# Edge masks of windowed attention as paired 64-row matmuls, issued after both heads' scores

## The chip, the cores and the metric

The kernel runs on the eight NeuronCores of one Trainium2 chip. Each core has its own engines (TensorE for matmuls, VectorE, ScalarE, GpSimd, and SyncE, here SP, which issues most transfers) and its own on-chip memory. The sequence is split: each core takes 2048 of the 16384 tokens and a halo of 128 on either side, and no core waits for another. The metric is the time of the slowest core in microseconds (us).

## What is computed

One encoder layer with two groups of heads beside each other (lines cut and joined, names shortened):

```python
h = rmsnorm(x, pre_norm_g)
q, k, v, g_a, u_p, g_p = split(h @ w_in)          # 512, 128, 128, 512, 512, 512 columns
a = banded_attention(q, k, v, rel_bias, sink) * silu(g_a)
p = multiscale_pool(u_p, pool_w, pool_scale) * silu(g_p)
x = x + rmsnorm(concat(a, p) @ w_out, post_norm_g)
```

The attention has 8 query heads of 64 and 2 key/value heads. A block of 128 queries looks at its own 128 keys and those of the blocks on both sides, 384 in all:

```python
s = q_block @ k_window.T / 8
valid = (abs(rel) <= 128) & (key_pos >= 0) & (key_pos < S)
s = where(valid, s + bias, -1e30)
m = maximum(max(s), sink); p = exp(s - m)
o = (p / (sum(p) + exp(sink - m))) @ v_window
```

The part of `valid` that depends on rel alone is in the bias table. The part on key_pos matters only at the two ends of the sequence, that is for the first 128 keys of the first core and the last 128 of the last.

## The kernel before

Each core works through 18 token blocks of 128 (16 of its own, 2 of halo), in four segments of 512 tokens. Weights stay on the chip in bf16; the x blocks are read, normalized, transposed on TensorE (L524) and kept as hT. From hT come k, v, q, the gates ga and gp, and the pool input u (L535, L544, L556, L568; L578 is the small matmul group `uh`, 16 tokens ahead of the first segment).

The order of all work is written out by hand in one text of steps, and every engine goes through the same text and issues its own part of each step. In it `qk.b.c` is pair c of query block b: two heads, g = 0 and g = 1, of the two key/value heads. Their scores need only 64 rows of the array, and the operands of g = 0 lie on partitions 0 to 63, those of g = 1 on 64 to 127. L596 computes a head's 128 x 384 scores into its own bank of sS; a wait on `dve_sc` holds it back until VectorE has read that head's scores of the pair before. L793 on VectorE adds the bias, takes the maximum and writes sc; L730 on ScalarE makes the exponentials. Then the probabilities are transposed, for blocks 0 to 2 and 15 by TensorE (`pt`, L606, copied by VectorE at L800), for the others by a transposing transfer (`dt`, L466 on SP). `pv` (L619) multiplies them with v, `on` (L811, L816) divides, `ot` (L627) transposes the result, L823 multiplies the gate in, and `oh` (L652) is the output projection, whose result goes through L736, L877, L879, L842 and L974 or L805 to the store. `oh`, `pt`, `ot`, the projections and `post` (L637) share five banks, and a step that takes a bank waits until it was read.

In blocks 0 and 15 every core adds the mask by one more matmul per head (L599): a row of ones as the weights, and mneg, a row of 0 or -1e30, as the moving operand, onto 128 of the 384 columns. On the six inner cores the mask is all zeros and the matmul is done all the same, since one program runs everywhere. mneg is made by GpSimd (L893) from mrow1, which ScalarE's queue loads at the start (L663) as one of five small transfers. L684 on the same queue writes the bias table to DRAM, that SP reads it back with skew (L439, L440) once the write has landed, and that SP's queue is in order, with x blocks (L426) and w_in blocks (L417) behind it. L867 (GpSimd) and L689 (ScalarE) cast w_in to bf16.

Block 0 falls in the first segment, whose order around it reads:

```
qk.0.0 xs.9 q.1.0
qk.0.1 cast.6 q.1.1 pt.0.0
qk.0.2 q.1.2 pv.0.0 cast.7 cast.8 cast.9 xt.9 pt.0.1
qk.0.3 q.1.3 pt.0.2 pv.0.1
qk.1.0 uh u.0.0
```

and block 15 in the last:

```
qk.15.0 on.13 oh.11.1 oh.12.0 sr.12
qk.15.1 ot.13 oh.12.1 of.11 sr.13 pv.14.0
qk.15.2 pt.15.0 on.14 pv.14.1 rs.12 sr.14 st.11 st.12 pv.14.2 oh.13.0 pv.14.3 pt.15.1 st.13
qk.15.3 pv.15.0 ot.14 of.12 oh.13.1 pt.15.2 oi.14.0 oh.14.0 pv.15.1 pt.15.3 of.13 ...
```

Of the kernel before, what the change touches and what calls it, by code (L numbers as in the profile page):

```python
# [7 lines left out]
F32 = mybir.dt.float32  # L8
BF16 = mybir.dt.bfloat16
# [8 lines left out]
EXT = TOK_CORE + 256  # L18
# [23 lines left out]
def keys_end(i):  # L42

    return 4 * i + 2 if i else 4
# [249 lines left out]
def build_nc():  # L294
    nc = bass.Bass("TRN2", target_bir_lowering=False)
    sig = {n: nc.alloc_semaphore(n) for n in SEMS}

    def din(name, shape):
        return nc.dram_tensor(name, list(shape), F32, kind="ExternalInput").ap()

    x_ext = din("x_ext", [EXT, D])
    kmask_row_d = din("kmask_row", [EXT])
    gpre_d = din("gpre", [128, 8])
    w_in_d = din("w_in", [D, D_IN])
    relb_d = din("rel_bias", [32, 8])
# [9 lines left out]
    def sb(name, shape, dt):  # L315
        return nc.alloc_sbuf_tensor("sb_" + name, list(shape), dt)
# [5 lines left out]
    B = sb("B", [128, 8, 385], F32)  # L322
    gpost = sb("gpost", [128, D], F32)
    ident = sb("ident", [128, 128], BF16)
    ones1 = sb("ones1", [1, 128], BF16)
    mneg = sb("mneg", [1, 2, 128], BF16)
    mrow1 = sb("mrow1", [1, 2, 128], F32)
    gpre = sb("gpre", [128, 8], F32)
    ps = sb("ps", [128, 4], F32)
    sinkb = sb("sinkb", [128, 8], F32)  # L330
# [38 lines left out]
    sS = nc.alloc_psum_tensor("sS", [128, 2, 512], F32)  # L369
# [126 lines left out]
    def pe_program():  # L496
        pe = nc.tensor
# [19 lines left out]
        for tok in ORDER:  # L517
            kind = tok[0]
            if kind == "xt":
# [3 lines left out]
                for dk in range(8):  # L523
                    m = pe.transpose(out=bank_b(tok)[:, dk, :], in_=xb[:, e % 2, dk * 128:(dk + 1) * 128], identity=ident[:])  # L524
                m.then_inc(sig["pe_group"], 1)
            elif kind == "k":
# [4 lines left out]
                for off, col, m_ in ht_pieces(c0, n):  # L531
                    for dk in range(8):
                        if i == 0 and dk % 4 == 0:
                            wait_job(dk // 4)
                        m = pe.matmul(bank(tok)[:, off:off + m_], lhsT=Win_b[:, dk, 512:640], rhs=hT[:, dk, col:col + m_], start=(dk == 0), stop=(dk == 7))  # L535
                m.then_inc(sig["pe_group"], 1)
            elif kind == "v":
# [3 lines left out]
                for li in range(ne):  # L541
                    col = (e0 + li) % RING_HT * 128
                    for dk in range(8):
                        m = pe.matmul(bank(tok)[:, li * 128:(li + 1) * 128], lhsT=hT[:, dk, col:col + 128], rhs=Win_b[:, dk, 640:768],  # L544
                                      start=(dk == 0), stop=(dk == 7))
                m.then_inc(sig["pe_group"], 1)
            elif kind == "qj":
# [6 lines left out]
                for c in range(4):  # L554
                    for dk in (2 * j, 2 * j + 1):
                        m = pe.matmul(bank(("q", 0, c)), lhsT=Win_b[:, dk, c * 128:(c + 1) * 128], rhs=hT[:, dk, 128:640], start=(dk == 0), stop=(dk == 7))  # L556
                    if j == 3:
                        m.then_inc(sig["pe_group"], 1)
            elif kind in ("q", "ga", "gp", "u") and tok[:2] != ("q", 0):
# [6 lines left out]
                for off, col, m_ in ht_pieces(c0, 512):  # L566
                    for dk in range(8):
                        m = pe.matmul(bank(tok)[:, off:off + m_], lhsT=Win_b[:, dk, wcol:wcol + 128], rhs=hT[:, dk, col:col + m_], start=(dk == 0), stop=(dk == 7))  # L568
# [12 lines left out]
            elif kind == "qk":  # L581
                b, c = tok[1:]
# [6 lines left out]
                    pe.wait_ge(sig["act_q"], 4 * s + c + 1)  # L589
                if c == 0:  # L590
                    pe.wait_ge(sig["act_k"], 1 + min(k for k in range(5) if keys_end(k) >= b + 3))
                for g in range(2):
                    if n > 1:
                        pe.wait_ge(sig["dve_sc"], 2 * (n - 2) + g + 1)
                    edge = {0: 0, 15: 1}.get(b)
                    m = pe.matmul(sS[:, g, 1 - g:385 - g], lhsT=qT[s % 2][64 * g:64 * g + 64, c, (b % 4) * 128:(b % 4 + 1) * 128],  # L596
                                  rhs=kT[64 * g:64 * g + 64, b * 128:b * 128 + 384], start=True, stop=(edge is None))
                    if edge is not None:
                        m = pe.matmul(sS[:, g, 1 - g + 256 * edge:129 - g + 256 * edge], lhsT=ones1[:, :], rhs=mneg[:, edge, :], start=False, stop=True)  # L599
                    m.then_inc(sig["pe_group"], 1)  # L600
            elif kind == "pt":
                n = PAIR_NO[tok[1:]]
                pe.wait_ge(sig["act_exp"], 2 * n)
# [18 lines left out]
            elif kind == "ot":  # L622
                b = tok[1]
# [33 lines left out]
    def act_program():  # L657
# [2 lines left out]
        act.dma_start(out=relb[:], in_=relb_d[:, :]).then_inc(sig["ld_e"], 16)  # L660
        act.dma_start(out=ohs, in_=onehot_d[:, :]).then_inc(sig["ld_e"], 16)
        act.dma_start(out=sinkb[:], in_=bass.AP(sink_d.tensor, 0, [[0, 128], [1, 8]])).then_inc(sig["ld_sink"], 16)
        act.dma_start(out=mrow1[:], in_=bass.AP(kmask_row_d.tensor, 0, [[0, 1], [EXT - 128, 2], [1, 128]])).then_inc(sig["ld_sink"], 16)  # L663
        act.wait_ge(sig["pool_small"], 1)
        act.activation(out=junk[:, 0:1], in_=nhalf[:], func=AF.Square).then_inc(sig["act_warm"], 1)
        junk_prev = ("act_warm", 1)
# [373 lines left out]
```

## Time and profile before

| | |
|---|---|
| time, median of 3 runs | 286.25 us (285.58 to 286.65) |
| profiled execution, slowest core (core 0) | 286.8 us, its span and its own time |
| spans of the eight cores | 282.4 to 286.8 us |
| TensorE matmuls busy, core 0 | 253.8 us, 88% |
| weight loads | 140.3 us, 49% |
| VectorE | 183.1 us, 64% |
| ScalarE | 175.7 us, 61% |
| GpSimd | 147.9 us, 52% |
| DMA | 52.24 MB, mean 182 GB/s |

The page describes the slowest core. Times in its timeline are from the start of that core's span. A busy TensorE isn't TensorE at its peak, because matmuls are pipelined and their listed durations overlap: what one costs is seen in the distance from its start to the next start. PE is TensorE, PEld its weight loads, DVE is VectorE, ACT ScalarE, POOL GpSimd, SPq and ACTq the transfers issued by SP and ScalarE. What is in brackets behind a row is the idle time of the engine before it and what ended that.

### The profile page before, as it was taken

How to read it: one execution, taken by the hardware profiler on the slowest of the kernel's cores; microseconds unless marked ns; L12 is line 12 of the kernel's file. 1: busy time of each engine (PE TensorE's matmuls, PEld its weight loads, DVE VectorE, ACT ScalarE, POOL GpSimd, SP SyncE). 2: the span in 40 equal slices, each digit the busy share in tenths (PEclk: the TensorE clock that was granted, in tenths of full speed). 3: DMA queues.
4: the chain of work that ended last, by engine and by line, in shares of the span. 5: the costliest groups of instructions: out<-in, count | busy, mean ns of one | idle time of the engine just before them, and what ended most of it. 6: DMA issues, size and time to landing. Idle time of an engine off the chain costs nothing.

```text
span 286.8 us, 7477 instructions; the slowest of 8 cores (282.4 to 286.8 us)
## 1 busy us (share of the span) xinstructions
PE 253.8 (88%) x1994; PEld 140.3 (49%) x2024; DVE 183.1 (64%) x450; ACT 175.7 (61%) x453; POOL 147.9 (52%) x202
## 2 busy tenths in 40 slices
PE   0687959999999899999999999999989899999970
PEld 0375444644565444456466765744434444445520
DVE  0241156566778668776765569777783878877753
ACT  3545647888665657767677586856664676675400
POOL 2353232579854787384366377232467437145462
PEclk9999999999999999999999999999999999999976
DMA  6799799959863979858946978576926596945051
GB/s 187 208 268 331 198 267 275 318 182 289 247 229 46 185 192 194 199 124 222 249 68 183 214 143 174 146 140 143 207 46 69 100 310 129 215 122 174 2 219 73
DMA packets 55083, 52.24 MB, mean 182 GB/s; under 512 B 40538, under 2 KB 43100, under 8 KB 55044
## 3 DMA queue, kind: packets, MB, share of 16 engines
q1 hardware_dynamic: 54208, 51.65, 72.6%
q10 hardware_dynamic: 836, 0.12, 0.7%
q8 instruction: 18, 0.29, 0.4%
q14 instruction: 21, 0.17, 0.3%
HBM read 33.92 MB, written 8.40 MB: 148 GB/s over the span
## 4 chain that ended last, share of the span: by engine, by line
PE 69%; DMA 9%; issue 8%; DVE 6%; POOL 2%; ACT 2%; SPq 2%; DVEq 0%; ACTq 0%; POOLq 0%
PE ring L568 27%; PE ring L652 16%; PE sS L596 5%; PE ring L524 4%; DMA y<-sb_os 3%; PE ob L619 3%; DMA sb_PT<-sb_P 3%; PE ring L535 3%; PE ring L544 3%; DMA sb_upT<-onehot 2%; PE ring L556 2%; PE ring L606 2%; ACT sb_P L730 1%; DVE sb_xb L752 1%; DVE sb_os L842 1%
## 5 line engine op out<-in xcount | busy, mean ns | idle before, releaser
L568 PE MATMUL ring<-sb_hT,sb_Win_b 128*128 128x512 bf16 (+4 forms) x597 | 111.1, 334 | 1.4 <-DVE sb_nm L793 0.6
L730 ACT ACTIVATE sb_P<-sb_sc,sb_nm 128x385 bf16<-128x385 f32 x128 | 77.9, 609 | 43.1 <-DVE sb_nm L793 37.5
L793 DVE CUSTOM_DVE_ANT_0 sb_sc<-sS,sb_B 128x385 f32<-128x385 f32 x128 | 66.5, 555 | 27.1 <-PE sS L596 22.0
L568 PEld LDWEIGHTS ring<-sb_hT,sb_Win_b 128*128 128x128 bf16 x608 | 52.2, 98 | 46.1 <-issue 3.8
L652 PE MATMUL ring<-sb_Wout_b,sb_G 128*128 128x512 bf16 x242 | 59.0, 386 | 3.7 <-issue 1.2
L974 POOL TENSOR_TENSOR sb_os<-sb_os,sb_slots 128x1024 f32<-128x1024 f32 (+1 forms) x16 | 35.4, 2219 | 14.5 <-DVE sb_os L842 14.5
L652 PEld LDWEIGHTS ring<-sb_Wout_b,sb_G 128*128 128x128 bf16 x256 | 23.9, 99 | 29.2 <-issue 6.0
L877 POOL TENSOR_SCALAR sb_r<-sb_ms 128x1 f32<-128x1 f32 x16 | 4.8, 299 | 52.9 <-ACT sb_junk L736 52.7
L736 ACT ACTIVATE sb_junk<-ring 128x512 bf16<-128x512 f32 x32 | 18.8, 588 | 15.7 <-PE ring L652 14.4
L842 DVE SCALAR_TENSOR_TENSOR sb_os<-ring,sb_rstd,sb_gpost 128x512 f32<-128x512 f32 x32 | 22.5, 744 | 8.3 <-POOL sb_rstd L879 6.7
L941 POOL TENSOR_TENSOR sb_ta<-sb_upT 128x527 f32<-128x527 f32 x16 | 17.0, 1063 | 18.2 <-ACT sb_upT L717 9.2
L709 ACT ACTIVATE sb_tt<-ring 128x512 f32<-128x512 f32 x32 | 18.6, 586 | 11.6 <-PE ring L568 8.4
L596 PE MATMUL sS<-sb_kT,sb_qT 64*128 64x384 bf16 x128 | 24.6, 332 | 1.0 <-DVE sb_nm L793 0.8
L759 DVE COPY sb_hT<-ring 128x1024 bf16<-128x1024 bf16 x18 | 12.4, 689 | 20.3 <-PE ring L524 20.3
L730 ACT ACTIVATION_READ_ACCUMULATOR sb_P<-sb_sc,sb_nm 128x1 f32 x128 | 23.9, 187 | 0.0
L769 DVE SCALAR_TENSOR_TENSOR sb_G<-sb_tt,ring 128x512 bf16<-128x512 f32 x32 | 21.4, 681 | 2.0 <-ACT sb_tt L709 1.9
L673 ACT ACTIVATE sb_junk<-sb_slots 128x1024 bf16<-128x1024 f32 x18 | 19.0, 1056 | 4.7 <-DMA sb_slots<-x_ext 3.7
L619 PE MATMUL ob<-sb_v,sb_PT 128*128 128x64 bf16 x384 | 19.8, 193 | 1.3 <-DMA sb_PT<-sb_P 1.3
L619 PEld LDWEIGHTS ob<-sb_v,sb_PT 128*128 128x128 bf16 x384 | 16.4, 98 | 9.3 <-issue 4.1
L816 DVE TENSOR_TENSOR sb_onorm<-ob,sb_rden 128x512 bf16<-128x512 f32 x16 | 11.1, 692 | 12.7 <-PE ob L619 9.7
L524 PE MATMUL ring<-sb_ident,sb_xb 128*128 128x128 bf16 x144 | 12.7, 239 | 4.6 <-DVE sb_xb L752 4.6
L871 POOL TENSOR_SCALAR sb_r<-sb_ms 128x1 f32<-128x1 f32 x18 | 4.4, 246 | 21.5 <-ACT sb_junk L673 20.8
(86 smaller groups left out, 314.5 us busy)
## 6 DMA issues: line engine op xcount, KB each, us to landing
sb_slots<-x_ext SPq DMA_DIRECT2D x34, 512.0 KB, 5.8
y<-sb_os SPq DMA_DIRECT2D x14, 512.0 KB, 5.3
sb_slots<-w_in SPq DMA_DIRECT2D x8, 512.0 KB, 10.8
sb_slots<-w_out SPq DMA_DIRECT2D x8, 512.0 KB, 6.2
sb_Wout_b<-w_in SPq DMA_DIRECT2D x4, 512.0 KB, 16.8
sb_G<-w_in SPq DMA_DIRECT2D x4, 512.0 KB, 19.0
sb_B<-tab_scr SPq DMA_DIRECT2D x4, 384.0 KB, 19.5
sb_os<-w_in SPq DMA_DIRECT2D x2, 512.0 KB, 12.7
```

The source lines that it names most:

```text
L524: m = pe.transpose(out=bank_b(tok)[:, dk, :], in_=xb[:, e % 2, dk * 128:(dk + 1) * 128], identity=ident[:])
L568: m = pe.matmul(bank(tok)[:, off:off + m_], lhsT=Win_b[:, dk, wcol:wcol + 128], rhs=hT[:, dk, col:col + m_], start=(dk == 0), stop=(dk == 7))
L596: m = pe.matmul(sS[:, g, 1 - g:385 - g], lhsT=qT[s % 2][64 * g:64 * g + 64, c, (b % 4) * 128:(b % 4 + 1) * 128], rhs=kT[64 * g:64 * g + 64 ...
L619: m = pe.matmul(ob[:, h * 64:(h + 1) * 64], lhsT=PT[:, (n - 1) % NPT, 3 * g + j, :], rhs=v[:, b + j, 64 * g:64 * g + 64], start=(j == 0), ...
L652: m = pe.matmul(bank(tok), lhsT=lhs, rhs=Wout_b[:, ek, half * 512:(half + 1) * 512], start=(ek == 0), stop=(ek == 7))
L673: act.activation(out=junk[:], in_=slot(("xs", e)), func=AF.Square, scale=1.0 / 32.0, accum_out=ms[:, e:e + 1]).then_inc(sig["act_sq"], 1)
L730: act.activation(out=P[:, (n - 1) % 3, 31 + 385 * g:416 + 385 * g], in_=sc[:, g, :], func=AF.Exp, bias=nm[:, g:g + 1], scale=-1.0, accum_o ...
L736: act.activation(out=junk[:, 0:512], in_=bank(tok), func=AF.Square, scale=1.0 / 32.0, accum_out=ms2[:, t, half:half + 1]).then_inc(sig["ac ...
L769: dve.scalar_tensor_tensor(out=G[s % 2][:, c + (4 if which == "gp" else 0), :], in0=tt[:, (n - 1) % 2, :], scalar=1.0, in1=bank(tok[1:]), ...
L793: dve.tensor_tensor_reduce(out=sc[:, g, :], in0=sS[:, g, 0:385], in1=B[:, 4 * g + c, ::-1], scale=-1.0, scalar=3e38, op0=ALU.add, op1=ALU. ...
L842: dve.scalar_tensor_tensor(out=os_[:, t % 2, cols], in0=bank(("oh", t, half)), scalar=rstd2[:, t:t + 1], in1=gpost[:, cols], op0=ALU.mult, ...
L974: pool.tensor_tensor(out=os_[:, t % 2, 0:n], in0=os_[:, t % 2, 0:n], in1=slot(tok)[:, 0:n], op=ALU.add).then_inc(sig["pool_res"], 1)
```

## The change

The two edge masks of a pair are computed with weights and moving operand of 64 rows each, on the half of the array that the head's scores use, in place of one row for both. For this ones1, mneg and mrow1 get 128 partitions. The host hands over a new input, kmask_ends, of 128 x 2 x 128 floats: ones, except for rows 0 and 64, which hold the key mask of the first and the last 128 keys. Since mneg = (mask - 1) x 1e30, the rows of ones give zeros, and the sum over the 64 rows is the same as before. The load of mrow1 moves to this input, in the same place of ScalarE's queue. On TensorE the order within an edge pair becomes scores of g = 0, scores of g = 1, mask of g = 0, mask of g = 1; before each mask followed its scores. The signals to VectorE stand on the masks as before. Pairs of blocks 1 to 14 are as they were.

```diff
     kmask_row_d = din("kmask_row", [EXT])
+    kmask_ends_d = din("kmask_ends", [128, 2, 128])
...
-    ones1 = sb("ones1", [1, 128], BF16)
-    mneg = sb("mneg", [1, 2, 128], BF16)
-    mrow1 = sb("mrow1", [1, 2, 128], F32)
+    ones1 = sb("ones1", [128, 128], BF16)
+    mneg = sb("mneg", [128, 2, 128], BF16)
+    mrow1 = sb("mrow1", [128, 2, 128], F32)
...
+                edge = {0: 0, 15: 1}.get(b)
                 for g in range(2):
                     if n > 1:
                         pe.wait_ge(sig["dve_sc"], 2 * (n - 2) + g + 1)
-                    edge = {0: 0, 15: 1}.get(b)
                     m = pe.matmul(sS[:, g, 1 - g:385 - g], lhsT=qT[s % 2][64 * g:64 * g + 64, c, (b % 4) * 128:(b % 4 + 1) * 128],
                                   rhs=kT[64 * g:64 * g + 64, b * 128:b * 128 + 384], start=True, stop=(edge is None))
-                    if edge is not None:
-                        m = pe.matmul(sS[:, g, 1 - g + 256 * edge:129 - g + 256 * edge], lhsT=ones1[:, :], rhs=mneg[:, edge, :], start=False, stop=True)
-                    m.then_inc(sig["pe_group"], 1)
+                    if edge is None:
+                        m.then_inc(sig["pe_group"], 1)
+                if edge is not None:
+                    for g in range(2):
+                        pe.matmul(sS[:, g, 1 - g + 256 * edge:129 - g + 256 * edge], lhsT=ones1[64 * g:64 * g + 64, :], rhs=mneg[64 * g:64 * g + 64, edge, :],
+                                  start=False, stop=True).then_inc(sig["pe_group"], 1)
...
-        act.dma_start(out=mrow1[:], in_=bass.AP(kmask_row_d.tensor, 0, [[0, 1], [EXT - 128, 2], [1, 128]])).then_inc(sig["ld_sink"], 16)
+        act.dma_start(out=mrow1[:], in_=kmask_ends_d[:, :, :]).then_inc(sig["ld_sink"], 16)
...
+        ends = np.ones((128, 2, 128), np.float32)
+        ends[[0, 64], 0] = km[:128]
+        ends[[0, 64], 1] = km[EXT - 128:]
+        m["kmask_ends"] = ends
```

## Rows read from the trace of the kernel before

**Rows 1.** Head of the page; span and mean granted TensorE clock of core 3.

```profile
span 286.8 us, 7477 instructions; the slowest of 8 cores (282.4 to 286.8 us)
core 3: 286.4 us, clock 0.985
```

**Rows 2.** Stretches, core 3: length, busy PE, PEld, DVE, ACT, POOL; clock, DMA share, GB/s.

```profile
20.00:30.00 10.00, 7.69 (x85) 5.28 (x85) 2.12 (x3) 2.65 (x5) 2.18 (x4) 1.00 0.99 202
55.00:90.00 35.00, 35.00 (x304) 18.75 (x300) 24.10 (x63) 26.08 (x62) 25.74 (x42) 1.00 0.70 236
252.00:270.00 18.00, 17.99 (x149) 9.53 (x148) 14.13 (x39) 11.53 (x36) 7.34 (x11) 1.00 0.40 122
```

**Rows 3.** Chain that ended last, core 3, start us, length us, what.

```profile
14.11 19.64 DMA sb_slots<-x_ext
```

**Rows 4.** Groups by line and form, core 0: count, busy us, mean ns, idle before.

```profile
L599 PE MATMUL sS<-sb_mneg,sb_ones 1*128 1x128 bf16 x16 | 3.6, 225 | 0.0
```

**Rows 5.** Timeline of TensorE, core 3, pair 0.1 and behind: start us, length us, engine, line.

```profile
49.19 0.33 PE L596 MATMUL sS<-sb_kT,sb_qT 64*128 64x384 bf16 x1
49.45 0.23 PE L599 MATMUL sS<-sb_mneg,sb_ones 1*128 1x128 bf16 x1
49.61 0.33 PE L596 MATMUL sS<-sb_kT,sb_qT 64*128 64x384 bf16 x1
49.88 0.23 PE L599 MATMUL sS<-sb_mneg,sb_ones 1*128 1x128 bf16 x1
50.03 1.90 PE L568 MATMUL ring<-sb_hT,sb_Win_b 128*128 128x512 bf16 x8
51.77 0.50 PE L606 MATMUL ring<-sb_ident,sb_P 128*128 128x128 bf16 x6
```

**Rows 6.** Timeline of TensorE, core 3, a pair without mask, then uh.

```profile
59.03 0.34 PE L596 MATMUL sS<-sb_kT,sb_qT 64*128 64x384 bf16 x2
59.30 0.96 PE L578 MATMUL ring<-sb_hT,sb_Win_b 128*128 128x16 bf16 x32
```

**Rows 7.** Timeline of core 3 around pair 0.0.

```profile
46.42 0.69 DVE L759 COPY sb_hT<-ring 128x1024 bf16<-128x1024 bf16 x1 [0.96 <-PE ring L524]
47.37 1.89 PE L568 MATMUL ring<-sb_hT,sb_Win_b 128*128 128x512 bf16 x8 [0.20 <-DVE sb_hT L759]
```

**Rows 8.** Timeline of GpSimd, core 3, last cast of the u columns.

```profile
56.61 0.69 POOL L867 TENSOR_SCALAR sb_Win_b<-sb_G,sb_gpre 128x512 bf16<-128x512 f32 x1 [0.66 <-DMA sb_G<-w_in]
```

**Rows 9.** Timeline of core 0: last u cast, uh, and a later wait.

```profile
54.37 0.69 POOL L867 TENSOR_SCALAR sb_Win_b<-sb_G,sb_gpre 128x512 bf16<-128x512 f32 x1 [1.77 <-DMA sb_G<-w_in]
55.64 0.96 PE L578 MATMUL ring<-sb_hT,sb_Win_b 128*128 128x16 bf16 x32
...
100.81 0.34 PE L619 MATMUL ob<-sb_v,sb_PT 128*128 128x64 bf16 x6 [1.33 <-DMA sb_PT<-sb_P]
```

**Rows 10.** DMA issues, core 0: the load of mrow1.

```profile
sb_mrow<-kmask_row ACTq DMA_DIRECT2D x1, 1.0 KB
```

**Rows 11.** Timeline of TensorE and VectorE, core 3, block 15.

```profile
253.69 0.56 DVE L793 CUSTOM_DVE_ANT_0 sb_sc<-sS,sb_B 128x385 f32<-128x385 f32 x1
253.92 0.32 PE L596 MATMUL sS<-sb_kT,sb_qT 64*128 64x384 bf16 x1
254.40 0.32 PE L596 MATMUL sS<-sb_kT,sb_qT 64*128 64x384 bf16 x1
257.91 0.69 DVE L816 TENSOR_TENSOR sb_onorm<-ob,sb_rden 128x512 bf16<-128x512 f32 x1 [0.61 <-DVE sb_rden L811]
259.22 0.40 PE L627 MATMUL ring<-sb_ident,sb_onorm 128*128 128x128 bf16 x4
265.84 0.55 DVE L800 COPY sb_PT<-ring 128x768 bf16<-128x768 bf16 x1
266.57 1.89 PE L652 MATMUL ring<-sb_Wout_b,sb_G 128*128 128x512 bf16 x8
```

**Rows 12.** Timeline of SP's queue, core 3: first read of the bias table.

```profile
20.14 2.32 SPq L439 DMA_DIRECT2D sb_B<-tab_scr  x1
```

## The prediction

> **What bounds the kernel now.** First I read the page's head and the table of the cores [rows 1], because the metric is the slowest of eight. They run from 282.4 to 286.8 us. The profiled execution's own time is its longest span, 286.8 us on core 0, 0.2% over the median of the three runs, 286.25 us. Sums are made on a core's own span and the difference is carried over to the median.
>
> Second, the stretches of core 3, a slow core [rows 2]. From 20 to 30 us the DMA engines are busy 0.99 of the time and TensorE only 7.69 of 10 us: transfers set the pace of the start. From 55 to 90 us TensorE is busy all 35.00 us, and in 252 to 270 us it is busy 17.99 of 18. So after the start this core follows TensorE: time taken off its queue in block 0 comes off the end, if nothing else is late. In the table of its start chain the piece that holds everything up is one x block, awaited for 19.64 us until 33.75 [rows 3].
>
> Third, the matmuls. The mask costs 16 matmuls of 225 ns, one for each of 8 pairs' two heads (4 pairs in block 0, 4 in block 15) [rows 4]. Their busy time, 3.6 us, is not what they cost: the starts tell more.
>
> **The change, part by part.**
>
> *One edge pair on TensorE.* In pair 0.1 the scores of head 0 start at 49.19, its mask at 49.45, the second scores at 49.61, the second mask at 49.88 and the next work at 50.03 [rows 5]: 0.84 us, all in single file. A pair without a mask, both score matmuls on their halves, starts at 59.03 and the next work at 59.30 [rows 6]: 0.27 us for both. The new order is both scores as in rows 6, then both masks. I take one mask step (50.03 - 49.88 = 0.15) for the two together, because they stand on the two halves just as the two scores do: 0.27 + 0.15 = 0.42, a saving of 0.42 us.
> Bounds: if the masks go one after the other, 0.27 + 0.30 = 0.57 and the saving is 0.27. If nothing waits for the scores to drain, the columns alone count: eight matmuls of 512 columns take 51.77 - 50.03 = 1.74 us [rows 5], 0.22 each, so 384 + 128 columns cost 0.22 and the saving is 0.62. I stay at 0.42, since in every row a different small matmul behind the scores waits the 0.27.
> The mask's weights go to the same rows of the array as the scores just before them. The Trainium skill ("TensorE: Matmul & The Clock Gate", Part 3, The mechanism) says that a weight load overlaps a running matmul only when it is for other row groups. By that rule the upper end falls away and 0.42 stays; without it the saving could be the 0.62 of the columns. No row of this kernel has two different matmuls in a row on one half, so the trace doesn't decide it.
>
> *Block 0.* Pair 0.0 gives nothing. The work behind it, q.1.0, waits for hT of block 8, whose copy is 46.42 + 0.69 = 47.11, and starts at 47.37 [rows 7]; finishing the pair earlier only lengthens that wait. Pairs 0.1 to 0.3 stand in an unbroken TensorE queue: 3 x 0.42 = 1.26 us. The moved step, head 0's mask behind head 1's scores, doesn't delay VectorE: the mask still starts 0.27 after the scores of head 0.
> What is late next is the halo of u_p (L578), which needs the last u columns of w_in cast. On core 3 GpSimd's last such cast starts on landing at 56.61 and ends at 57.30; L578 starts at 59.30 [rows 6, 8]. There is room for 2.0 us, so 1.26 fits. On core 0 the cast ends at 54.37 + 0.69 = 55.06 and L578 starts at 55.64 [rows 9]: room for 0.58 only.
>
> *The larger transfer.* mrow1 was 1.0 KB [rows 10]. It becomes 128 x 256 floats, 131 KB, still on ScalarE's queue at the start, ahead of the bias table's way through DRAM. Its issue hides beside SP's first loads. Its bytes don't hide on core 3: at the 202 GB/s of 20 to 30 us [rows 2] they cost 0.65 us. The lower end is zero, if they go in gaps of the first microseconds; the upper is twice 0.65, 1.3, if its 1 KB pieces cost double. I take 0.55, a little of it in gaps. The Trainium skill ("Trainium Kernel Development and Optimization", Key Constraints) says that queues issued from different engines share the same 16 DMA engines and interleave; that is the reason to charge it at all, and by it the charge is 0.65 where the engines are full. Rows 2 agree as far as they go, with 0.99 busy.
> The memset of ones1, the one GpSimd operation for mneg and the enlarged tiles act on at most 256 elements per partition, as mneg's did before. I put them at nothing, since GpSimd does them ahead of block 0 beside the projections; if that cover were gone, each would cost at most the 0.69 us of L867's 512 elements [rows 8].
>
> *Block 15.* Here the waits eat pairs. In pair 15.0 head 1's scores wait for VectorE, whose read of the pair before runs 253.69 + 0.56 = 254.25; head 0 starts at 253.92 and head 1 only at 254.40 [rows 11]. Head 0's mask now goes behind that wait. TensorE leaves the pair at about the same time, saving 0; VectorE has another pair of steps (L831, L842) to do before it reads this one, so it isn't hurt.
> Pair 15.1: ot.13 (L627) starts at 259.22 and could go 0.42 earlier, but its input is L816 at 257.91 + 0.69 = 258.60 [rows 11]. With the handover from VectorE to TensorE of rows 7, 47.37 - 47.11 = 0.26, it starts at 258.86: 0.36 saved. Pair 15.2: a full 0.42 more, 0.78 in all; then pv.14.3, the division after it and the copy L800 at 265.84 move by 0.78 [rows 11]. Pair 15.3 saves nothing on top: oh.13.1 at 266.57 needs the bank that this copy (265.84 + 0.55 = 266.39) frees, 0.18 after it, so it moves with VectorE, by 0.78. From there to the end it is one chain (L606, L800, L842, L816, L627, L652), so 0.78 reaches the end. With the bounds of a pair it is 2 x 0.27 = 0.54 to 0.36 + 0.62 = 0.98.
>
> *The sum.* A core like 3: + 0.55 - 1.26 - 0.78 = -1.5 us. A core like 0: the later w_in eats the block-0 part (0.58 of room, less 0.55), leaving -0.8. Core 0 was slow for another reason: TensorE waited 1.33 us for a transposing transfer at 100.81 [rows 9], and later transfers again. Such waits hit a core by chance and are not touched. The slowest core is sometimes of one kind, sometimes of the other; between -0.8 and -1.5 I take -1.05 from the median: 286.25 - 1.05 = **285.2 us**.
>
> **The rivals.**
> *A, the early saving reaches the end in full.* The 131 KB fall into gaps and the cores like 3 set the maximum: -1.26 - 0.78 = -2.0 us, 284.2 us. With the upper end of a pair (3 x 0.62 + 0.98) it is -2.8, 283.4. For it: TensorE is busy 35.00 of 35 us. Against it: the 0.99 of DMA.
> *B, the masks don't overlap* and the change doesn't do what it says: 0.27 per pair, 0.55 - 3 x 0.27 - 0.54 = -0.8 on cores like 3, -0.5 on cores like 0: 285.6 us.
> *C, slower: the transfer at the start.* The table's write (L684) stands behind the 131 KB in ScalarE's queue, and SP can't issue L439 at 20.14 before it has landed; behind L439 stand x blocks and the last four w_in blocks on SP's queue [rows 12]. If this and the bytes together delay the start by more than the 2.04 us saved on cores like 3 (or 0.58 + 0.78 = 1.36 on cores like 0), the kernel gets slower; a delay of 3.5 us gives 286.25 + 3.5 - 2.04 = 287.7 us. Against it: at 202 GB/s the 131 KB have long passed before 20.14, as the mask's transfer is among the first five on its queue.
>
> **How the numbers follow.** The forecast, within about 0.5 us of 285.2, has 0.5; A 0.27; B 0.15; C 0.08. The range reaches from A's 283.6 to 286.9, which takes in B and a mild C. What a measurement can tell from no change is about 0.5%, 1.43 us, so faster means under 284.8. That is nearly all of A and a fifth of the forecast: 0.37. Slower means over 287.7: about half of C, 0.04, and 0.01 for chance. The rest, 0.58, is within 0.5%.
>
> **What would show it.** In the profile after: the two scores and two masks of pair 0.1 starting within some 0.27 us and the next work 0.42 after the first (0.57 for B, 0.22 for the upper end). L578 on a core like 3 about 0.7 us earlier, with the first pair about 0.55 later. Pair 15.0 still 0.8 long with its hole between the heads; L627 of ot.13 right behind L816. DMA bytes up by 0.13 MB. The forecast is wrong if the x block that ended at 33.75 lands over 1 us later, if L578 waits for casts on all cores, or if TensorE's granted clock, 0.985 of the full 2.4 GHz in the mean of core 3 [rows 1], falls over a longer stretch.

## The result and the profile after

The kernel after takes 285.64 us in the median, the kernel before 286.56 us in the same measurement, 0.92 us more. The ratio of the two is 0.9953, with a 95% interval of 0.9935 to 0.9971: 0.47% faster, or 286.56 x 0.0047 = 1.3 us. No change, a ratio of 1, lies outside the interval, but the gain is under the bound of 0.5% that the prediction took. The ratios here, and the means over the cores in the experiments, leave out the few executions in which some cores ran in a slower state of the chip; the medians don't. The forecast of 285.2 us was 0.4 us too low, and its range holds the time.

The profiled execution of the kernel after took 286.09 us, and its longest span is 284.9 us, so 1.2 us lie around the span. The head of the page and the table of its cores, which answer to [rows 1]:

```profile
span 284.9 us, 7477 instructions; the slowest of 8 cores (280.0 to 284.9 us)
PE 250.2 (88%) x1994; PEld 138.6 (49%) x2024; DVE 182.8 (64%) x450; ACT 175.5 (62%) x453; POOL 148.2 (52%) x202
DMA packets 55223, 52.37 MB, mean 184 GB/s; under 512 B 40552, under 2 KB 43240, under 8 KB 55184
```

```profile
core 0: 284.9 us, clock 0.990
...
core 3: 283.3 us, clock 0.996
core 4: 280.0 us, clock 0.996
```

The bytes grew by the forecast 0.13 MB. The mask matmuls, by line and form on core 0, against [rows 4]:

```profile
L603 PE MATMUL sS<-sb_mneg,sb_ones 64*128 64x128 bf16 x16 | 1.9, 217 | 0.0
```

One of them still takes 217 ns (225 before), but the group is busy 1.9 us in place of 3.6, because the two of a pair now run at the same time. What a pair costs is seen in the starts. Pair 0.1 on TensorE, core 3 (start, length), against [rows 5]:

```profile
47.89 0.34 PE L597 MATMUL sS<-sb_kT,sb_qT 64*128 64x384 bf16 x2
48.06 0.22 PE L603 MATMUL sS<-sb_mneg,sb_ones 64*128 64x128 bf16 x2
48.22 1.90 PE L569 MATMUL ring<-sb_hT,sb_Win_b 128*128 128x512 bf16 x8
```

Scores, masks and the start of the next work: 48.22 - 47.89 = 0.33 us, against 0.84 before and 0.42 forecast. The masks follow the scores after 0.17 us, where the prediction took 0.27. The saving is 846 - 324 = 522 ns by the unrounded starts, about 0.10 more than forecast.

Behind pair 0.0 the next work waits for hT as it did before, now for 0.72 us in place of 0.20 [rows 7]:

```profile
46.07 1.89 PE L569 MATMUL ring<-sb_hT,sb_Win_b 128*128 128x512 bf16 x8 [0.72 <-DVE sb_hT L763]
```

On core 0 the pool's halo is late next, as the prediction feared: L579 waits 1.05 us for the last u cast, and that waited for its w_in block ([rows 9] before):

```profile
54.82 0.69 POOL L871 TENSOR_SCALAR sb_Win_b<-sb_G,sb_gpre 128x512 bf16<-128x512 f32 x1 [1.76 <-DMA sb_G<-w_in]
...
55.82 0.94 PE L579 MATMUL ring<-sb_hT,sb_Win_b 128*128 128x16 bf16 x32 [1.05 <-POOL sb_Win_b L871]
```

Block 15 on core 3, against [rows 11]:

```profile
251.80 0.32 PE L597 MATMUL sS<-sb_kT,sb_qT 64*128 64x384 bf16 x1
...
252.28 0.32 PE L597 MATMUL sS<-sb_kT,sb_qT 64*128 64x384 bf16 x1 [0.16 <-DVE sb_nm L797]
...
252.28 0.37 PE L603 MATMUL sS<-sb_mneg,sb_ones 64*128 64x128 bf16 x2
...
252.58 3.63 PE L656 MATMUL ring<-sb_Wout_b,sb_G 128*128 128x512 bf16 x16
...
255.79 0.69 DVE L820 TENSOR_TENSOR sb_onorm<-ob,sb_rden 128x512 bf16<-128x512 f32 x1 [0.61 <-DVE sb_rden L815]
...
256.73 0.38 PE L631 MATMUL ring<-sb_ident,sb_onorm 128*128 128x128 bf16 x4 [0.20 <-DVE sb_onorm L820]
...
262.82 0.55 DVE L804 COPY sb_PT<-ring 128x768 bf16<-128x768 bf16 x1
...
263.51 1.89 PE L656 MATMUL ring<-sb_Wout_b,sb_G 128*128 128x512 bf16 x8
```

The hole between the two heads of pair 15.0 is still there, 0.48 us from scores to scores. The transposes of ot.13 (L631) start 256.73 - 251.80 = 4.93 us behind the pair's first scores, before 259.22 - 253.92 = 5.30: 0.37 earlier, and they now wait for L820, as forecast (0.36). oh.13.1 starts 263.51 - 251.80 = 11.71 us behind them, before 12.65: 0.94 earlier, forecast 0.78.

To see where the time went on all cores, each profile was cut at three starts: first scores of pair 0.1, `uh`, first scores of pair 15.0. In us, from the starts in the traces ("excess" is what a core needs over the least):

```
                          before                  after
pair 0.1 to uh            10.11 on all 8 cores    8.54 on 5; 8.62, 8.96, 9.66 (core 0)
uh to pair 15.0, least    194.63                  194.64
  its excess, by core     0.0 to 2.4              0.0 to 1.3
pair 15.0 to the end      32.38 to 32.43 on 4     31.45 to 31.49 on 6
  with a clock stretch    33.94 to 34.24 on 4     33.12 and 33.18 on 2
span, mean of the cores   284.7                   282.0
```

Block 0 gives 1.57 us (3 x 0.52) where no cast is late, the middle hands all of it on, and block 15 gives 0.94. That is 2.5 us on an undisturbed core, before the price of the larger transfer, which falls ahead of these stretches. The measured gain is 1.3. The experiments ask what the pair's saving consists of, what the transfer takes back, and why the rest is not seen.

The "clock stretch" is 3.41 us in which TensorE is granted 1.2 GHz in place of 2.4, inside the last projections. Stretches of the kernel after (length, busy PE, PEld, DVE, ACT, POOL, clock, DMA share, GB/s), two of core 0 and the second of them on core 3:

```profile
268.00:272.00 4.00, 2.43 (x24) 1.31 (x22) 2.94 (x6) 0.99 (x4) 2.88 (x4) 1.00 0.32 131
272.00:276.00 4.00, 3.48 (x8) 1.31 (x10) 3.21 (x4) 0.00 (x0) 3.25 (x2) 0.57 0.28 112
```

```profile
272.00:276.00 4.00, 3.48 (x16) 1.50 (x16) 3.18 (x4) 0.69 (x2) 3.26 (x2) 1.00 0.28 111
```

With 0.57 of the clock, core 0 does 8 matmuls where core 3 does 16. TensorE's part of the tail has gaps there (on core 0 it was busy 2.43 of the 4.00 us ahead, first row). A core with such a stretch ends some 1.5 to 1.8 us later (the row "with a clock stretch"); some cores of each of these two profiles have it, others don't.

### The profile page after: what moved, and what is told of

The parts are those of the page before. It is cut to its first block, busy times and chain, and to the rows that moved or that the text cites. A ratio compares the mean times of both kernels' runs of the same rounds, so it can differ in the third digit from the quotient of the medians.

```text
span 284.9 us, 7477 instructions; the slowest of 8 cores (280.0 to 284.9 us)
## 1 busy us (share of the span) xinstructions
PE 250.2 (88%) x1994; PEld 138.6 (49%) x2024; DVE 182.8 (64%) x450; ACT 175.5 (62%) x453; POOL 148.2 (52%) x202
## 4 chain that ended last, share of the span: by engine, by line
PE 62%; SPq 13%; DMA 10%; issue 6%; DVE 4%; POOL 3%; ACT 2%; DVEq 0%; POOLq 0%; ACTq 0%
PE ring L569 28%; PE ring L656 17%; DMA sb_G<-w_in 6%; SPq L418 6%; PE sS L597 5%; SPq L427 4%; DMA y<-sb_os 3%; PE ob L623 3%; PE ring L545 2%; PE ring L536 2%; PE ring L610 2%; PE ring L631 1%; SPq L440 1%; DVE sb_os L846 1%; PE ring L525 1%
## 5 line engine op out<-in xcount | busy, mean ns | idle before, releaser
L881 POOL TENSOR_SCALAR sb_r<-sb_ms 128x1 f32<-128x1 f32 x16 | 4.8, 299 | 51.7 <-ACT sb_junk L740 51.5
L597 PE MATMUL sS<-sb_kT,sb_qT 64*128 64x384 bf16 x128 | 22.2, 333 | 1.1 <-DVE sb_nm L797 1.0
L820 DVE TENSOR_TENSOR sb_onorm<-ob,sb_rden 128x512 bf16<-128x512 f32 x16 | 11.1, 692 | 12.4 <-PE ob L623 9.4
L875 POOL TENSOR_SCALAR sb_r<-sb_ms 128x1 f32<-128x1 f32 x18 | 5.5, 303 | 21.2 <-ACT sb_junk L677 20.6
```

## The experiments

No kernel leaves work out. s_all_old and s_all_new add matmuls whose mask is zero; s_big_alone and s_big_x4 load 0.13 and 0.52 MB of which one row is read. Ratios are to the kernel before, measured beside it, with 95% intervals. The last number is what the mean span of the eight cores changed by, in us, with its 95% bound: it tells what a typical core gained, where the ratio tells what the slowest did.

```
s_order      0.9958  0.9931 to 0.9985   new order, masks of one row            -1.0 +- 0.3
s_rows       0.9961  0.9933 to 0.9990   masks of 64 rows, old order            -1.7 +- 0.4
s_all_old    1.0989  1.0959 to 1.1018   old form in all 64 pairs              +29.1 +- 0.6
s_all_new    1.0108  1.0067 to 1.0149   new form in all 64 pairs               +1.7 +- 0.4
s_small      0.9932  0.9905 to 0.9958   after, with 2 KB loaded                -2.5 +- 0.4
s_big_alone  1.0021  1.0001 to 1.0040   before, with the 131 KB load           +0.2 +- 0.3
s_big_x4     1.0054  1.0022 to 1.0086   before, with four such loads           +0.9 +- 0.5
s_late       0.9943  0.9912 to 0.9974   after, load some 14 us later           -2.3 +- 0.4
s_blk0       0.9976  0.9947 to 1.0005   s_small, new form in block 0 alone     -0.8 +- 0.3
s_blk15      1.0001  0.9970 to 1.0032   s_small, new form in block 15 alone    +0.1 +- 0.3
s_after2     0.9953  0.9915 to 0.9991   the kernel after once more             -1.9 +- 0.4
s_best       0.9925  0.9897 to 0.9953   s_small with the old order             -2.3 +- 0.3
```

### What the pair's saving consists of

**s_order**: the new order with the masks of one row, and the small load of before.

```diff
-                    if edge is not None:
-                        m = pe.matmul(sS[...], lhsT=ones1[:, :], rhs=mneg[:, edge, :], start=False, stop=True)
-                    m.then_inc(sig["pe_group"], 1)
+                    if edge is None:
+                        m.then_inc(sig["pe_group"], 1)
+                if edge is not None:
+                    for g in range(2):
+                        pe.matmul(sS[...], lhsT=ones1[:, :], rhs=mneg[:, edge, :], ...).then_inc(sig["pe_group"], 1)
```

> The kernel before with the new order alone: both heads' scores, then both masks, each mask still from one row (both at partition 0), and the 1 KB load. Theory 1 (the gap of 0.27 us behind scores is a change of the array's shape, 64 rows to one, and each such change costs about 0.1 us): scores to masks 0.27, the masks one behind the other some 0.06 to 0.1 apart, then 0.15: a pair costs about 0.5 us, and the time is 0.4 to 0.6% under before. Theory 2 (the masks must wait for the scores' columns whatever their shape and the gain comes from two halves working at once): 0.27 + 0.15 + 0.15 = 0.57 us, 0.3 to 0.4% under before.

Measured: 0.9958, as the first theory had it. A pair of block 0, core 3, on TensorE, and its weight loads:

```profile
49.40 0.34 PE L596 MATMUL sS<-sb_kT,sb_qT 64*128 64x384 bf16 x2
49.67 0.28 PE L602 MATMUL sS<-sb_mneg,sb_ones 1*128 1x128 bf16 x2
49.88 0.82 PE L568 MATMUL ring<-sb_hT,sb_Win_b 128*128 128x512 bf16 x3
```

```profile
49.40 0.10 PEld L596 LDWEIGHTS sS<-sb_kT,sb_qT 64*128 64x128 bf16 x2
49.67 0.11 PEld L602 LDWEIGHTS sS<-sb_mneg,sb_ones 1*128 1x128 bf16 x2 [0.17 <-issue]
```

The pair takes 49.88 - 49.40 = 0.48 us: with masks of one row the order is worth 0.84 - 0.48 = 0.36. The masks still come 0.27 behind the scores, and their weights are loaded only at 49.67: the 0.27 belongs to the step from an operand of 64 rows to one of 1 row.

**s_rows**: masks of 64 rows on their halves, in the order of before (scores 0, mask 0, scores 1, mask 1), with the 131 KB load. The diff is against the kernel after.

```diff
                 for g in range(2):
...
+                    if edge is not None:
+                        m = pe.matmul(sS[...], lhsT=ones1[64 * g:64 * g + 64, :], rhs=mneg[64 * g:64 * g + 64, edge, :], start=False, stop=True)
+                    m.then_inc(sig["pe_group"], 1)
-                if edge is not None:
-                    for g in range(2):
-                        pe.matmul(...).then_inc(sig["pe_group"], 1)
```

> The kernel after with the masks on 64 rows of both halves but in the old order: scores 0, mask 0, scores 1, mask 1 (and the 131 KB load). Theory 1: without a change of shape mask 0 starts 0.17 behind scores 0, scores 1 go at once on the other half, mask 1 0.17 behind them: 0.17 + 0.02 + 0.17 + 0.15, about 0.5 us per pair. Theory 2 (order makes the gain): 0.27 + 0.15 + 0.27 + 0.15 = 0.84 as before, and with the transfer the time is 0 to 0.3% above before.

Measured: 0.9961, within the scatter of the kernel after, and a pair shorter than either theory had it. A pair of block 0, core 3, matmuls and then weight loads:

```profile
48.35 0.34 PE L597 MATMUL sS<-sb_kT,sb_qT 64*128 64x384 bf16 x2
48.53 0.22 PE L600 MATMUL sS<-sb_mneg,sb_ones 64*128 64x128 bf16 x2
48.68 1.90 PE L569 MATMUL ring<-sb_hT,sb_Win_b 128*128 128x512 bf16 x8
```

```profile
48.35 0.10 PEld L597 LDWEIGHTS sS<-sb_kT,sb_qT 64*128 64x128 bf16 x2
48.37 0.10 PEld L600 LDWEIGHTS sS<-sb_mneg,sb_ones 64*128 64x128 bf16 x2
```

The pair takes 48.68 - 48.35 = 0.33 us, the same as with the new order. The second head's scores start within 0.01 us of the first's, although mask 0 stands ahead of them in the program, and both masks come behind. So with 64-row masks the order is worth nothing (0.33 us in both); the rows are what counts. The masks' weights are loaded from 0.02 us after the start of the scores, while the scores stream through the same rows of the array.

The starts within one pair 0.1 of core 3, in ns from its first scores, put side by side:

```
          scores      mask weights  masks        next work
before    0, 423      261, 684      266, 688     846
s_order   0, 4        265, 280      270, 335     483
s_rows    0, 7        11, 18        173, 180     328
after     0, 3        10, 14        172, 175     324
```

The two numbers are those of the two heads. Behind 384 columns the mask starts after 172 ns when it has the scores' 64 rows, and after 266 ns when it has 1. The difference, about 0.10 us, is what the change of shape costs.

The same price explains the whole table, and the 0.15 us behind the last mask, which the prediction took as given. Eight matmuls of 512 columns take 1.74 us [rows 5], so 384 columns take 0.163 us and 128 take 0.054. The kernel before runs two scores and two masks in single file and changes the rows four times (64 to 1, 1 to 64, 64 to 1, 1 to the 128 of the next work): 0.846 - 2 x (0.163 + 0.054) = 0.412, or 0.103 for each change. s_order runs one of the scores beside the other and changes twice: 0.483 - 0.163 - 2 x 0.054 = 0.212, or 0.106 each. The kernel after runs both scores side by side, and both masks, and changes once, from the masks to the next work: 0.324 - 0.163 - 0.054 = 0.107. A pair without mask does too: 0.27 - 0.163 = 0.107 [rows 6]. So of the 0.52 us that a pair saves some 0.31 are three changes of rows, and 0.21 is the second head beside the first. This is worked out from 1, 64 and 128 rows, the only ones that occur here.

**s_all_old and s_all_new**: the old form and the new one in all 64 pairs, with a mask of zeros in blocks 1 to 14. That makes 56 more masked pairs. The first is built on the kernel before, the second on the kernel after.

```diff
+    mzero = sb("mzero", [128, 1, 128], BF16)          # 1 row in s_all_old
...
-                edge = {0: 0, 15: 1}.get(b)
+                edge = {0: 0, 15: 1}.get(b, 2)
+                mk = mzero if edge == 2 else mneg
```

> The kernel before with a mask in all 64 pairs (a row of zeros in blocks 1 to 14), in the old form. A pair without mask costs 0.27 us and one with it 0.84, so TensorE gets 56 x 0.57 = 32 us more work. If it is the bound from block 0 to the end, the time rises by 25 to 32 us (9 to 11%); what is missing to 32 is idle time of TensorE that the masks fill.

> The kernel after with a mask in all 64 pairs (zeros in blocks 1 to 14), in the new form. By the after trace a masked pair costs 0.32 us, so 56 x 0.05 = 3 us more than after (1% above it, 0.5% above before). By the 0.42 us of the prediction it would be 56 x 0.15 = 8.4 us (2.5% above before). The difference to the all-old kernel is 56 x 0.52 = 29 us plus the 8 edge pairs' share, if a pair's saving is carried in full; 24 us by the 0.42.

Measured: 1.0989 for the old form, 28.4 us over before, as expected; 1.0108 for the new one, 3.1 us over before, twice the 0.5% that was expected. The traces, in which the changes around block 15 and the start can be cut off, give from the first scores to those of pair 15.0 in the mean of the cores: before 208.09, s_all_old 236.89, after 206.73, s_all_new 209.23. That is 28.80 / 56 = 0.51 us per old mask pair (0.84 - 0.27 = 0.57 by the starts) and 2.50 / 56 = 0.045 us per new one (0.33 - 0.27 = 0.06). In the middle of the kernel, core 3 of s_all_new and, below it, of s_all_old:

```profile
121.88 0.34 PE L599 MATMUL sS<-sb_kT,sb_qT 64*128 64x384 bf16 x2
122.05 0.22 PE L605 MATMUL sS<-sb_mzero,sb_ones 64*128 64x128 bf16 x2
122.20 1.90 PE L658 MATMUL ring<-sb_Wout_b,sb_G 128*128 128x512 bf16 x8
```

```profile
122.51 0.33 PE L598 MATMUL sS<-sb_kT,sb_qT 64*128 64x384 bf16 x1
122.78 0.23 PE L601 MATMUL sS<-sb_mzero,sb_ones 1*128 1x128 bf16 x1
122.93 0.33 PE L598 MATMUL sS<-sb_kT,sb_qT 64*128 64x384 bf16 x1
123.20 0.23 PE L601 MATMUL sS<-sb_mzero,sb_ones 1*128 1x128 bf16 x1
123.36 0.82 PE L654 MATMUL ring<-sb_Wout_b,sb_G 128*128 128x512 bf16 x3
```

This settles the price of a pair on TensorE, away from what surrounds blocks 0 and 15. It isn't all that s_all_new pays: by the ratios it is 3.1 + 1.3 = 4.4 us over the kernel after, and only 2.50 of that lie ahead of block 15. Behind it its least tail is 32.40 us against 31.45, 0.95 more, since on all eight cores TensorE waits 0.72 to 0.91 us there for a transposing transfer, which no other of these kernels does. On core 3:

```profile
263.41 0.33 PE L625 MATMUL ob<-sb_v,sb_PT 128*128 128x64 bf16 x6 [0.72 <-DMA sb_PT<-sb_P]
```

In the mean of the cores s_all_new is 1.7 + 1.9 = 3.6 us over the kernel after, close to 2.50 + 0.95; the intervals are too wide to say more of the 4.4.

### What the transfer takes back

**s_small**: the kernel after, with the mask's row read twice from the old input, 1 KB each into rows 0 and 64, and the ones in the other rows set by GpSimd.

```diff
-        act.dma_start(out=mrow1[:], in_=kmask_ends_d[:, :, :]).then_inc(sig["ld_sink"], 16)
+        act.wait_ge(sig["pool_mneg"], 2)
+        act.dma_start(out=mrow1[0:1, :, :], in_=bass.AP(kmask_row_d.tensor, 0, ...)).then_inc(sig["ld_sink"], 16)
+        act.dma_start(out=mrow1[64:65, :, :], in_=bass.AP(kmask_row_d.tensor, 0, ...)).then_inc(sig["ld_sink"], 16)
...
+        pool.memset(mrow1[:], 1.0).then_inc(sig["pool_mneg"], 1)
```

> The kernel after, but mrow1 gets only its two rows 0 and 64 by two transfers of 1 KB each; the other rows are set to one by GpSimd. If the 131 KB at the start cost about 0.55 us of the end (the prediction's term), this is 0.3 to 0.7 us faster than the kernel after, 0.6 to 0.8% under the kernel before, and the first edge pair on a typical core is about half a microsecond earlier. If the transfer is hidden, it is as fast as the kernel after (0.4 to 0.5% under before). If the transfer is what keeps the slowest core up (rival C), it gains over 1 us on the kernel after.

**s_big_alone**: the kernel before, with nothing changed but the load, 131 KB in place of 1 KB. **s_big_x4**: the same and three more such loads into a buffer not yet in use, 0.52 MB in all.

```diff
-    mrow1 = sb("mrow1", [1, 2, 128], F32)
+    mrow1 = sb("mrow1", [128, 2, 128], F32)
...
-        act.dma_start(out=mrow1[:], in_=bass.AP(kmask_row_d.tensor, 0, ...)).then_inc(sig["ld_sink"], 16)
+        act.dma_start(out=mrow1[:], in_=kmask_ends_d[:, :, :]).then_inc(sig["ld_sink"], 16)
+        act.dma_start(out=sc[...], in_=kmask_ends_d[:, :, :]).then_inc(sig["ld_sink"], 16)   # s_big_x4 alone, three times
```

> The matmuls of the kernel before, with the 131 KB transfer of the kernel after in place of the 1 KB one (row 0 is used). By the prediction's term it is 0 to 0.65 us slower than before (0 to 0.25%); if the transfer is hidden 0; by rival C over 1.3 us slower. The edge pairs cost 0.84 us each as before.

> As the run before it, with the same 131 KB loaded four times one behind the other (three of them into sc, which isn't used yet), 0.52 MB in all. If bytes at the start are paid at some 202 GB/s, the first edge pair and the end are about 1.5 to 2.6 us later than before (0.5 to 0.9%). If they fall into gaps, under 0.5 us. If the queue position matters (the table's write behind them), more than bytes alone, over 3 us.

**s_late**: the kernel after, with the 131 KB issued some 14 us into the kernel.

> The kernel after, with the 131 KB load issued behind the three small loads of step xq.3, at about 14 us, in place of the start. Same bytes, but behind the one-hot load and the table's write on ScalarE's queue. If only bytes count, it equals the kernel after. If the place at the start delays the one-hot load, the first TensorE matmul (L499's) comes 0.3 us or more earlier than in the kernel after and the first scores too, and the time is 0.2 to 0.5 us less. The mask is used at some 43 us, so nothing waits for it.

Measured: s_small 0.9932, s_big_alone 1.0021, s_big_x4 1.0054, s_late 0.9943. The matmul part without the load is -0.68%, the load without the matmul part +0.21% (0.6 us), and their sum, -0.47%, is what the kernel after shows. Three more such loads cost (0.54 - 0.21)% of 286.9 = 0.95 us, 0.3 us each. All intervals are some 0.2 to 0.3% wide to either side, so the agreement of the sum is closer than they warrant. That four loads cost something is shown; one alone costs between 0.0 and 1.1 us by its interval, and 0.2 +- 0.3 us in the mean of the cores. One place where the price of the four can go is seen in s_big_x4. GpSimd and TensorE, core 3, last u cast and `uh`:

```profile
57.98 0.69 POOL L871 TENSOR_SCALAR sb_Win_b<-sb_G,sb_gpre 128x512 bf16<-128x512 f32 x1 [0.90 <-DMA sb_G<-w_in]
...
58.98 0.94 PE L579 MATMUL ring<-sb_hT,sb_Win_b 128*128 128x16 bf16 x32 [1.12 <-POOL sb_Win_b L871]
```

In the kernel before no core waited here; with four loads the stretch from pair 0.1 to `uh` was 10.77, 11.30 and 11.72 us on three cores in place of 10.11, because w_in landed later (GpSimd's last u cast ended at 55.1 us in the mean of the cores, against 52.1 before). A late w_in isn't the load's alone, though: in the profile of s_blk0 below, with the 2 KB, one core took 11.52 us to `uh`, with 1.80 of waiting for the cast. Moving the load (s_late) gave 0.1% less than the kernel after, which can't be told from nothing, nor from the whole price of the load: whether it matters where these bytes stand stays open.

### The two blocks apart

**s_blk0** and **s_blk15**: s_small with the new form in block 0 alone, or in block 15 alone, and one-row masks in the old order in the other.

```diff
+                half = b == 0                         # b == 15 in s_blk15
...
+                    if edge is not None and not half:
+                        m = pe.matmul(sS[...], lhsT=ones1[0:1, :], rhs=mneg[0:1, edge, :], start=False, stop=True)
...
-                if edge is not None:
+                if half:
```

> Small load, new form in block 0 alone; block 15 with one row in the old order. Block 0's saving is 3 x 0.52 = 1.56 us by the after trace, and core 3 of after took it off between the scores of pair 0.1 and L578 (9.84 to 8.27 us). If it reaches the end, 0.3 to 0.5% under before. From the first scores of block 15 to the last VectorE addition the undisturbed cores need 28.98 us, as before.

> Small load, new form in block 15 alone; block 0 with one row in the old order. By the prediction 0.78 us, by the after trace 0.94 (28.98 to 28.04 us from the first scores of block 15 to the last VectorE addition, core 3): 0.25 to 0.4% under before. Of four pairs' 2.1 us on TensorE the rest is eaten by waits: by pair 15.0 (held by VectorE) and by the copies behind pair 15.3. If all four counted, it would be 0.7% under before. Pair 0.1 to L578 takes 9.84 us as before.

Measured: 0.9976 and 1.0001. The parts give -0.24% and 0.00%, the whole s_small -0.68%: block 0 gave a little less than was expected of it, and block 15 nothing. The traces show each part's own saving: s_blk0 has 8.54 us from pair 0.1 to `uh` on 4 of its cores (8.55 on a fifth) and the old tail, 32.39 us at least; s_blk15 has the old 10.11 us and a tail of 31.71 us at least, 0.7 shorter. But in its profile 6 of 8 cores have the clock stretch, and end 33.05 to 33.73 us after pair 15.0; in that of s_blk0 it is 2 of 8. Those 1.3 to 2 us on most cores would hide a gain of 0.7. The runs without a profile speak for it in part: a mean granted clock under 0.991, as most cores with the stretch have, was recorded for 66% of the cores of s_blk15 and 54% of s_blk0, against 37% of the kernel before and 32% of s_best beside them. (s_order, another kernel in between, has it on 5 of 8 cores of its profile, and a clock under 0.991 on 64%.) But it isn't all. In the mean of the cores the parts give -0.8 and +0.1 us, together -0.7 +- 0.5, and s_best -2.3 +- 0.3, so chance doesn't explain the difference; and even those cores of s_blk15 with a clock of 0.991 and over are no shorter than the kernel before's (283.8 against 283.5 us). Shown are the savings from stretch to stretch on undisturbed cores; why two halves of the change give less than the whole, and how the metric's gain is shared between the blocks, stays open.

### The kernel after again, and the best version

> The kernel after once more, beside the next three on one chip: 0.4 to 0.6% under before (0.47% in its first measurement).

Measured: 0.9953, the same as in the first measurement.

**s_best**: 64-row masks in the old order with the small load (the diffs of s_rows and s_small together).

> 64-row masks in the old order (scores 0, mask 0, scores 1, mask 1) and the small load, two transfers of 1 KB. The run with rows in the old order showed scores 0 and 1 starting 7 ns apart and both masks 0.17 us behind them, although the first mask stands before the second scores. Then the order is worth nothing, and this equals the run with the small load and the new order: 0.6 to 0.75% under before, the best of all, a pair at 0.33 us.

Measured: 285.02 us in the median, 0.9925. With s_small (0.9932) it is the best of these kernels; the two can't be told apart, as the order is worth nothing. It keeps the whole gain of the change and pays for no new input. Against the kernel after it is 0.3% faster by the difference of the ratios, and the intervals overlap.

## Why the prediction was right, and where it was not

**What bounds the kernel**: right. From `uh` to pair 15.0 the least time is 194.63 us before and 194.64 after, so what block 0 saves is carried through undiminished on a core that waits for no transfer. One sentence of it was wrong, that the profiled execution's own time is its span of 286.8 us: that was the span alone, and in the runs since 1.1 to 1.2 us lie around it. The execution profiled before thus took some 287.9 us, over 1 us more than the median. The forecast isn't touched, since it was a difference taken from the median.

**One edge pair**: right in mechanism, mis-sized. "0.27 + 0.15 = 0.42" was 0.17 + 0.15 = 0.32. The step that failed is "in every row a different small matmul behind the scores waits the 0.27": those rows all change the number of rows as well, and s_order shows that the 0.27 goes with that, as its 1-row masks still wait it. The overlap of the two masks, and the 0.15 behind them, were right. The saving is 0.52 us, between the forecast and the 0.62 that the columns alone would give.

What the prediction drew on from the Trainium skill ("TensorE: Matmul & The Clock Gate", Part 3, The mechanism), that a weight load overlaps a running matmul only on other row groups, does not hold here: in the kernel after, the masks' weights start to load 10 ns into the 333 ns of the scores on the same 64 rows. The same section says that matmuls start strictly in program order; in s_rows the second head's scores start at 7 ns and mask 0, ahead of them in the program, at 173. Here the measurements decide.

**Block 0**: right in its places, not in all its sizes. Pair 0.0 gives nothing and lengthens the wait for hT (0.20 to 0.72 us); pairs 0.1 to 0.3 give 3 x 0.52 = 1.57 in place of 1.26; on core 0 the u cast is late and leaves 10.11 - 9.66 = 0.45 of it, where 0.58 of room less 0.55 for the transfer was forecast. The room of 0.58 left out the step from GpSimd to TensorE, which takes 55.82 - 55.51 = 0.31 us on core 0; 0.27 was there. And the last cast ended 55.51 - 46.16 = 9.35 us behind the first scores of pair 0.1, before 55.06 - 45.53 = 9.53, so that counted from there w_in came 0.18 us earlier and not 0.55 later. Its landing scatters: on the eight cores before, the last cast ended between 1.4 and 9.5 us behind pair 0.1. So the 0.45 that was left, where nothing was forecast, is chance.

**The transfer**: borne out as far as it can be. 0.55 us was taken, 0.6 measured (s_big_alone), but between 0.0 and 1.1 by its interval, so that the nearness is luck in part. "The first pair about 0.5 us later" couldn't be seen: core 3's first scores came at 44.95 against 46.25 us, and the mean of the cores at 43.33 against 43.32. The start of a core moves by 2 us and more from profile to profile, so the price is read from the times alone.

**Block 15**: 0.78 forecast, 0.94 found. Pair 15.0 is not 0: from its first scores to the next work it takes 252.58 - 251.80 = 0.78 us, against 254.81 - 253.92 = 0.89 before, 0.11 less, though the end is set by ot.13 behind it. The next work of before:

```profile
254.81 0.82 PE L652 MATMUL ring<-sb_Wout_b,sb_G 128*128 128x512 bf16 x3
```

The step to ot.13 was right (0.36 forecast, 0.37 found), and the following pairs give 0.57 in place of 0.42, of which 0.10 is the pair's size; where the last 0.05 comes from wasn't traced.

**The sum**: the terms of a core like 3 came out 0.31 + 0.16 - 0.05 = 0.42 us better than forecast, and the result, -1.3 us by the ratio and -0.9 by the medians, lies about the forecast -1.05. By the measured terms a core like 3 gains 1.57 + 0.94 - 0.6 = 1.9 us and one like 0 gains 0.45 + 0.94 = 1.4 (its late cast already holds the transfer). Over the runs the mean of the cores fell by 1.9 +- 0.4 us (s_after2), as for a core like 3, and the metric by 1.3, as for one like 0. So choosing between the two kinds of core was right; that -1.05 came so near the result is luck in part, since every term of the pairs was put too low and block 0 was to give a core like 0 nothing. (The two profiles alone give 284.7 - 282.0 = 2.7 us for the mean of the cores, but the execution profiled before was a long one, with 4 cores against 2 in the stretch.)

The slowest is core 0 in the profile after: it lost 1.1 us to the late cast, 1.3 us to transfers in the middle (195.98 against 194.64) and 1.6 us to the clock stretch. The last two occur before as well (2.4 us in the middle and a stretch on core 0) and tend to cancel in the difference. The late cast doesn't: in the profile before `uh` waits for one on no core, since TensorE comes to it 1.6 us later, and after, it keeps back block 0's saving on the cores where w_in lands late. On core 0 that costs 1.05 us, as shown above. In the profile of s_after2 `uh` waits for a cast on three cores, for 0.27, 1.06 and 1.25 us, and one of the three, core 1, has the longest span of all. So the cores have drawn apart: the slowest lay 2.0 us over their mean before, and 2.6 after, in the measurement of s_after2. That the late cast makes all of this difference is argued, not shown.

One bound doesn't fit the prediction's own sums: the range starts at "A's 283.6", where A gives 284.2 and, with the upper end of a pair, 283.4. Nothing hangs on it.

**The rivals.** A, the full -2.0 us, isn't what the kernel as built shows: the interval of its first measurement ends at -0.65%, 1.9 us. The number holds without the 131 KB: s_small and s_best are 0.68% and 0.75% under before, 1.95 and 2.15 us. But A reached it with pairs of 0.42 us, and an undisturbed core saves 2.5. It was right that the early saving is handed on, and wrong that it reaches the slowest core whole. B, masks one after the other, is refuted: 0.52 per pair, both masks within 3 ns of each other. C, slower through the start, is refuted: the first read of the bias table is issued by SP at 19.64 on core 3, before at 20.14 [rows 12], and even four such loads cost only 0.54%, 1.5 us:

```profile
19.64 0.38 SPq L440 DMA_DIRECT2D sb_B<-tab_scr  x1
```

## What to carry to other kernels

A small matmul between larger ones should have the same rows of the array as its neighbours: here a mask of 64 rows that multiplies mostly zeros costs 0.03 us, and one of a single row 0.29 (0.06 and 0.57 a pair). Where an operand must be widened for that, widen it on the chip: the padding that came by DMA took back some 0.6 of an undisturbed core's 2.5 us by the ratios, which allow 0 to 1.1. And where the metric is the slowest of eight cores, expect less than a typical core's saving (here 1.3 of 1.9 us) if what is saved was time in which a late transfer could hide: the cores on which it is late keep waiting for it.

## What was not expected of the hardware

A change of the operand's rows between two matmuls costs about 0.10 us, beyond the columns: 266 against 172 ns from the scores to the mask, and 0.103 to 0.107 us by the four sums above, also from 64 rows to 128. Weights load beside a running matmul even on the same rows, as long as the shape stays (10 ns after its start), and with a new shape only behind it (261 ns). A matmul on the idle half of the array starts ahead of one that stands before it in the program and waits for the busy half, so 64-row work on both halves need not be interleaved by hand. And a stretch of 3.41 us at 1.2 GHz, in a tail where TensorE's work has gaps, appears on some cores and not on others of the same program, and costs 1.5 to 1.8 us each time (1.3 to 2.0 in s_blk15); what decides on which cores wasn't found.
